# Two-layer gMLP/Fourier + window-attention backbone on eight cores: the conditioning product in four column groups of TensorE

## The edit

The stationary operand `scdup` shrinks from 128 to 32 columns (16 copies of silu(c), 16 of silu(c_ctx)). The eight chunks of a block are written to four column groups: chunk k goes to PSUM partitions 32*(k mod 4) to 32*(k mod 4)+31, so two chunks add up in each group, and four partial sums stand one under the other. VectorE copies all of it to SBUF without a bias. The four are joined later, by a selector: `sel2` (128x2) has a one in column 0 for one row of silu(c) in each group, and in column 1 for one row of silu(c_ctx); `selx` and `selg` are the two columns spread to 128x128. By channel, a product with `sel2` as the moving operand takes the place of the transpose, and VectorE adds the bias from `bT` (bias by channel). As a row, a product with `selx` or `selg` as the stationary operand is followed by a second one, of one partition, that adds the bias row `brow`.

The 24 bias DMAs that copy to 128 partitions are gone; in their place come two small ones in layer 0 (one row of 4 KB, one of 128x24 numbers) and three in layer 1.

```diff
-    scdup0, modg = b.t("scdup", [128, 8, 128]), b.t("modg", [128, D])
+    scdup0, modg = b.t("scdup", [128, 8, 32]), b.t("modg", [128, D])
...
     def ada(l, cb):
...
     for k in range(8):
-        i = e.matmul(out=P.f[z][:, 0:256], lhsT=scd_[l][:, k, :], rhs=st[:, k, :], start=k == 0, stop=k == 7)
+        g = 32 * (k % 4)
+        i = e.matmul(out=P.f[z][g:g + 32, 0:256], lhsT=scd_[l][:, k, :], rhs=st[:, k, :], start=k < 4, stop=k >= 4)
...
-        i = e.transpose(out=P.f[z][:, j * 128:(j + 1) * 128], in_=mod[:, ch * 128:(ch + 1) * 128], identity=identF[:])
+        i = e.matmul(out=P.f[z][:, 2 * j:2 * j + 2], lhsT=mod[:, ch * 128:(ch + 1) * 128], rhs=sel2[:], start=True, stop=True)
...
     z, n = take(key)
     e.wait_ge(*P.emptied(("ada", key[1], 11)))
-    e.wait_ge(*C.at("ones", 0))
+    e.wait_ge(*C.at("brow", 1 if key[1] == 0 else 4))
     e.wait_ge(P.free[z], n)
-    e.matmul(out=P.f[z][:], lhsT=onesF[p0:p0 + 1, :], rhs=mod[p0:p0 + 1, c0:c0 + 512], start=True, stop=True
+    e.matmul(out=P.f[z][:], lhsT=selg[:] if key[0] == "gc" else selx[:], rhs=mod[:, c0:c0 + 512], start=True, stop=False)
+    e.matmul(out=P.f[z][:], lhsT=selx[p0:p0 + 1, :], rhs=row[p0:p0 + 1, b0:b0 + 512], start=False, stop=True
              ).then_inc(P.full[z], 1)
...
     def ada(l, cb, dst):
-    e.wait_ge(*C.at("aw", (l, cb)))
     e.wait_ge(*P.filled(("ada", l, cb)))
-    e.tensor_tensor(out=dst, in0=P.f[z][:, 0:256], in1=adab_[l][cb % len(adab_[l])][:], op=ALU.add).then_inc(P.free[z], 1)
+    e.tensor_copy(out=dst, in_=P.f[z][:, 0:256]).then_inc(P.free[z], 1)
...
-    e.tensor_copy(out=ap(modT[l], q * 4, [[16, 2], [1, 4]]), in_=ap(P.f[z], 0, [[64, 2], [128, 4]])).then_inc(P.free[z], 1)
+    if q == 0:
+        e.wait_ge(*C.at("brow", 1 if l == 0 else 4))
+    e.tensor_tensor(out=ap(modT[l], q * 4, [[16, 2], [1, 4]]), in0=ap(P.f[z], 0, [[1, 2], [2, 4]]),
+                    in1=ap(bT_[l], q * 4, [[0, 2], [1, 4]]), op=ALU.add).then_inc(P.free[z], 1)
...
     e.tensor_copy(out=identB[:], in_=identF[:]).then_inc(*C.done("identB", 0))
+    e.tensor_reduce(out=sel2[:], in_=ap(identF, 0, [[16, 2], [32, 4]]), axis=mybir.AxisListType.X, op=ALU.add).then_inc(*C.done("selr", 0))
+    e.wait_ge(*C.at("selr", 0))
+    e.tensor_copy(out=selx[:], in_=ap(sel2, 0, [[0, 128]]))
+    e.tensor_copy(out=selg[:], in_=ap(sel2, 1, [[0, 128]])).then_inc(*C.done("sel", 0))
...
     def ada_load(l, cb, n):
-    m = len(adab_[l])
-    if cb >= m:
-        e.wait_ge(*P.emptied(("ada", l, cb - m)))
-    e.dma_start(out=adab_[l][cb % m][:], in_=bass.AP(d_ada_b, l * 3 * D + cb * 256, [[0, 128], [1, 256]])
-                ).then_inc(*C.landed("aw", (l, cb), cb % n))
```

More of the change, by code:

```diff
@@ L189, in build @@
     d_ident = din("ident", [128, 128])
-    d_ada_w, d_ada_b = din("ada_w", [2, 128, 12 * 2048]), din("ada_b", [2, 3 * D])
+    d_ada_w, d_ada_b, d_bT = din("ada_w", [2, 128, 12 * 2048]), din("ada_b", [2, 3 * D]), din("ada_bT", [2, 128, 24])
     d_win0, d_wout0 = din("w_in_ab", [128, 8 * 2560]), din("w_out_ab", [128, 8 * D])
@@ L205, in build @@
     M = Map(nc, lo, nc.sbuf_usable_end - lo)
-    identF, identB, onesF = M.t("identF", [128, 128]), M.t("identB", [128, 128], BF16), M.t("onesF", [128, 128])
+    identF, identB = M.t("identF", [128, 128]), M.t("identB", [128, 128], BF16)
+    sel2, selx = M.t("selc", [128, 2]), M.t("selx", [128, 128])
     cc, ng, sc = M.t("cc", [128, 16]), M.t("ng", [128, 16]), M.t("sc", [128, 16])
@@ L236, in build @@
     yTc = a.t("yTc", [128, 8, 256], BF16)
-    scdup0, modg = b.t("scdup", [128, 8, 128]), b.t("modg", [128, D])
+    scdup0, modg = b.t("scdup", [128, 8, 32]), b.t("modg", [128, D])
+    selg, bT0 = b.t("selg", [128, 128]), b.t("bTa", [128, 24])
     tabc = a.t("tabc", [128, 2, 512], BF16)
     gx0, gc0 = a.t("gx0", [128, D]), a.t("gc0", [128, D])
-    adab0 = [a.t("adab%d" % i, [128, 256]) for i in range(4)]
+    brow0 = a.t("brow0", [128, D])
     a = ek.again()
     awst1 = [a.t("awstl%d" % i, [128, 8, 256]) for i in range(2)]
-    scdup1 = a.t("scdupl", [128, 8, 128])
+    scdup1 = a.t("scdupl", [128, 8, 32])
     mod1, gx1 = a.t("mod1", [128, 3 * D]), a.t("gx1", [128, D])
-    adab1 = [a.t("adabl%d" % i, [128, 256]) for i in range(2)]
+    brow1, bT1 = a.t("brow1", [128, D]), a.t("bTb", [128, 24])
     winc = ek.again().t("winc", [128, 5, 8, 512], BF16)
@@ L316, in build @@
     on_t.append(Map(nc, r1.at - 1024, 1024).t("on1", [128, 256]))
-    awst_, scd_, adab_ = (awst0, awst1), (scdup0, scdup1), (adab0, adab1)
+    awst_, scd_, bT_ = (awst0, awst1), (scdup0, scdup1), (bT0, bT1)
     def steps_1():
@@ L466, in modT_of, with bcast @@
                 ch = q * 4 + j
-                i = e.transpose(out=P.f[z][:, j * 128:(j + 1) * 128], in_=mod[:, ch * 128:(ch + 1) * 128], identity=identF[:])
+                i = e.matmul(out=P.f[z][:, 2 * j:2 * j + 2], lhsT=mod[:, ch * 128:(ch + 1) * 128], rhs=sel2[:], start=True, stop=True)
             i.then_inc(P.full[z], 1)
-        def bcast(key, mod, p0, c0):
+        def bcast(key, mod, c0, row, p0, b0):
             z, n = take(key)
             e.wait_ge(*P.emptied(("ada", key[1], 11)))
-            e.wait_ge(*C.at("ones", 0))
+            e.wait_ge(*C.at("brow", 1 if key[1] == 0 else 4))
             e.wait_ge(P.free[z], n)
-            e.matmul(out=P.f[z][:], lhsT=onesF[p0:p0 + 1, :], rhs=mod[p0:p0 + 1, c0:c0 + 512], start=True, stop=True
+            e.matmul(out=P.f[z][:], lhsT=selg[:] if key[0] == "gc" else selx[:], rhs=mod[:, c0:c0 + 512], start=True, stop=False)
+            e.matmul(out=P.f[z][:], lhsT=selx[p0:p0 + 1, :], rhs=row[p0:p0 + 1, b0:b0 + 512], start=False, stop=True
                      ).then_inc(P.full[z], 1)
@@ L511, in pe @@
             ada(0, cb)
+        e.wait_ge(*C.at("sel", 0))
         for q in range(4):
@@ L566, in pe @@
                 c0 = (D if w == "ar" else 0 if l == 0 else 2 * D) + cb * 512
-                bcast((w, l, cb), modg if l == 0 else mod1, 64 if w == "gc" else 0, c0)
+                bcast((w, l, cb), modg if l == 0 else mod1, c0, brow0 if l == 0 else brow1, 64 if l and w == "gx" else 0, cb * 512)
             elif w == "cturn":
@@ L952, in scdup_of @@
         def scdup_of(l):
-            e.tensor_copy(out=scd_[l][:, :, 0:64], in_=ap(sc, 0, [[1, 8], [0, 64]]))
-            e.tensor_copy(out=scd_[l][:, :, 64:128], in_=ap(sc, 8, [[1, 8], [0, 64]])).then_inc(*C.done("scdup", l))
+            e.tensor_copy(out=scd_[l][:, :, 0:16], in_=ap(sc, 0, [[1, 8], [0, 16]]))
+            e.tensor_copy(out=scd_[l][:, :, 16:32], in_=ap(sc, 8, [[1, 8], [0, 16]])).then_inc(*C.done("scdup", l))
         def ada(l, cb, dst):
             z, n = P.of(("ada", l, cb))
-            e.wait_ge(*C.at("aw", (l, cb)))
             e.wait_ge(*P.filled(("ada", l, cb)))
-            e.tensor_tensor(out=dst, in0=P.f[z][:, 0:256], in1=adab_[l][cb % len(adab_[l])][:], op=ALU.add).then_inc(P.free[z], 1)
+            e.tensor_copy(out=dst, in_=P.f[z][:, 0:256]).then_inc(P.free[z], 1)
         def modT_of(l, q):
@@ L1257, in vrstd @@
             e.tensor_tensor(out=s[:, 9:10], in0=s[:, 8:9], in1=mhalf[:, 0:1], op=ALU.pow).then_inc(*C.done("vrs", tag))
-        e.memset(mhalf[:], -0.5)
-        e.memset(onesF[:], 1.0).then_inc(*C.done("ones", 0))
-        e.wait_ge(*C.at("ones", 0))
+        e.memset(mhalf[:], -0.5).then_inc(*C.done("half", 0))
+        e.wait_ge(*C.at("half", 0))
         for w, k in S1:
@@ L1390, in sp @@
         e.dma_start(out=ng[:], in_=d_ng.ap()).then_inc(*C.landed("consp", 0, 0))
+        e.dma_start(out=brow0[0:1, :], in_=bass.AP(d_ada_b, 2 * D, [[0, 1], [1, D]])).then_inc(*C.landed("brow", 0, 0))
+        e.dma_start(out=bT0[:], in_=d_bT.ap()[0]).then_inc(*C.landed("brow", 1, 0))
         for t in range(4):
@@ L1452, in sp @@
                 ada_load(l, cb, 4 if l == 0 else 2)
+                if l == 1 and cb == 0:
+                    e.dma_start(out=brow1[0:1, :], in_=bass.AP(d_ada_b, 4 * D, [[0, 1], [1, D]])).then_inc(*C.landed("brow", 2, 0))
+                    e.dma_start(out=brow1[64:65, :], in_=bass.AP(d_ada_b, 5 * D, [[0, 1], [1, D]])).then_inc(*C.landed("brow", 3, 0))
+                    e.dma_start(out=bT1[:], in_=d_bT.ap()[1]).then_inc(*C.landed("brow", 4, 0))
             elif w in ("wol", "wlt"):
@@ L1535 @@
 _TB = None
-KEYS = ("x", "ctx", "cc", "ng", "ngrow", "ident", "ada_w", "ada_b", "w_in_ab", "w_out_ab", "v_norm_g", "spatial_w", "spatial_b",
+KEYS = ("x", "ctx", "cc", "ng", "ngrow", "ident", "ada_w", "ada_b", "ada_bT", "w_in_ab", "w_out_ab", "v_norm_g", "spatial_w", "spatial_b",
         "tab1", "tab2", "fc", "tabc", "w_in_c", "w_out_c", "sink_logit", "final_g", "rope_cos", "rope_sin", "wmask")
@@ L1556, in host_inputs @@
         "ident": _TB["ident"], "ada_w": np.stack([cols(ada_w[0], 256), cols(ada_w[1], 256)]), "ada_b": f(inputs["ada_b"]),
+        "ada_bT": f(f(inputs["ada_b"]).reshape(2, 24, 128).transpose(0, 2, 1)),
         "w_in_ab": cols(win, 512), "w_out_ab": rows(wout),
```

## What the kernel has to compute

```python
def adaln(cond, w, b):
    m = jax.nn.silu(cond) @ w + b
    return jnp.split(m, 3, axis=-1)
...
    shift, scale, gate = adaln(c[:, None, :], ada_w[layer], ada_b[layer])
    shift_c, scale_c, gate_c = adaln(c_ctx, ada_w[layer], ada_b[layer])
    h = rms_norm(x, norm_g[layer]) * (1.0 + scale) + shift
...
    x = x + gate * y
```

## Baseline

| | |
|---|---|
| median of 3 runs | 1413.77 us (1411.69 to 1415.47) |
| the profiled execution, its time | 1412.41 us |
| span of its slowest core (core 0) | 1410.9 us |
| spans of the other cores | 1386.5 to 1403.2 us |
| mean granted clock of TensorE, core 0 | 0.943 |
| TensorE busy with matmuls, core 0 | 1288.8 us, 91% of the span |
| VectorE, ScalarE, GpSimd busy | 57%, 47%, 30% |
| blocks of conditioning (L458) | 24, each of 16 matmul records |

### Its profile

One profiled execution on the slowest core, in us unless ns is written; L12 is line 12 of the kernel. 1 busy time (PEld: TensorE's weight loads), 2 busy tenths in 40 slices (PEclk: granted clock), 3 DMA queues, 4 the chain that ended last, 5 costly groups with the idle time before them and its releaser, 6 DMA issues.

```text
span 1410.9 us, 31148 instructions; the slowest of 8 cores (1386.5 to 1410.9 us)
## 1 busy us (share of the span) xinstructions
PE 1288.8 (91%) x9596; PEld 709.8 (50%) x9596; DVE 809.0 (57%) x1643; ACT 665.0 (47%) x1149; POOL 429.0 (30%) x565
## 2 busy tenths in 40 slices
PE   4887999979999796779999999999999999999985
PEld 3633455536664344634555555555555555555543
DVE  0345216642324342736777777777777777777763
ACT  1142113312121213515666666666767666666774
POOL 0014106612123521013334243333333343433321
PEclk9777779989999997989999999999999999999997
DMA  9876214345563578441102120211112021202001
GB/s 270 297 255 206 95 38 143 103 116 174 164 195 100 132 139 220 161 170 46 46 31 77 46 75 33 74 48 46 61 52 71 31 76 46 76 32 76 17 32 46
DMA packets 60334, 145.16 MB, mean 103 GB/s; under 512 B 5648, under 2 KB 38032, under 8 KB 53392
## 3 DMA queue, kind: packets, MB, share of 16 engines
q1 hardware_dynamic: 59456, 137.93, 30.0%
q0 software_dynamic: 720, 5.24, 2.2%
HBM read 114.98 MB, written 33.42 MB: 105 GB/s over the span
## 4 chain that ended last, share of the span: by engine, by line
PE 79%; DMA 8%; issue 3%; DVE 3%; POOL 3%; SPq 2%; ACT 1%; DVEq 0%; POOLq 0%; ACTq 0%
PE p L726 20%; PE p L491 10%; PE p L755 10%; PE p L791 8%; PE p L707 8%; PE p L773 6%; PE p L458 5%; PE p L483 5%; DMA s_adabl<-ada_b 1%; DMA yT_scratch<-s_ya 1%; DMA xb_scratch<-s_xbo 1%; PE p L783 1%; DMA s_adab<-ada_b 1%; PE p L715 1%; PE p L735 1%
## 5 line engine op out<-in xcount | busy, mean ns | idle before, releaser
L921 ACT ACTIVATE s_PT<-p 128x512 bf16<-128x512 f32 x632 | 356.1, 600 | 195.2 <-PE p L755 184.3
L726 PE MATMUL p<-s_winc,s_hTl 128*128 128x512 bf16 x1280 | 296.5, 379 | 0.0
L1358 POOL TENSOR_TENSOR s_og<-s_on,s_sgl 128x256 bf16<-128x256 f32 x128 | 94.0, 735 | 356.8 <-DVE s_on L1230 356.8
L726 PEld LDWEIGHTS p<-s_winc,s_hTl 128*128 128x128 bf16 x1280 | 125.3, 98 | 147.6 <-issue 0.8
L491 PE MATMUL p<-s_hT,s_win 128*128 128x512 bf16 x768 | 189.8, 399 | 6.9 <-ACT s_win L800 6.0
L483 PE MATMUL p<-s_win,s_hT 128*128 128x512 bf16 x512 | 128.5, 405 | 22.5 <-DVE s_vh L1002 14.1
L1214 DVE TENSOR_TENSOR s_PT<-s_PT,s_maskb 128x512 bf16<-128x512 bf16 x248 | 126.0, 518 | 30.5 <-ACT s_PT L921 29.0
L755 PE MATMUL p<-s_qT,s_kTd 128*128 128x512 bf16 x376 | 128.5, 382 | 2.0 <-ACT s_PT L921 0.9
L707 PE MATMUL p<-s_wout,s_yTg 128*128 128x512 bf16 x504 | 122.1, 386 | 8.2 <-DMA s_yTg<-yT_scratch 8.2
L491 PEld LDWEIGHTS p<-s_hT,s_win 128*128 128x128 bf16 x768 | 76.3, 101 | 103.2 <-issue 41.1
L791 PE MATMUL p<-s_wo,s_ogT 128*128 128x512 bf16 x512 | 122.5, 383 | 1.5 <-ACT s_ogT L928 1.5
(11 more groups left out here) (171 smaller groups left out, 1972.5 us busy)
## 6 DMA issues: line engine op xcount, KB each, us to landing
s_xt<-x SPq DMA_DIRECT2D x32, 512.0 KB, 7.2
s_x1t<-x SPq DMA_DIRECT2D x32, 512.0 KB, 3.6
out<-s_x1t SPq DMA_DIRECT2D x32, 512.0 KB, 2.7
s_awst<-ada_w SPq DMA_DIRECT2D x12, 1024.0 KB, 12.5
s_awstl<-ada_w SPq DMA_DIRECT2D x12, 1024.0 KB, 6.1
s_awst<-w_in_ab SPq DMA_DIRECT2D x10, 1024.0 KB, 10.5
s_yTg<-yT_scratch SPq DMA_DIRECT2D x14, 512.0 KB, 4.9
s_winc<-w_in_c POOLq DMA_DIRECT2D x5, 1024.0 KB, 10.6
```

What stands on the lines that cost most here:

```text
L726: i = e.matmul(out=P.f[z][:], lhsT=hT1[k % 2][:, kk, :], rhs=winc[:, blk, kk, :], start=kk == 0, stop=kk == 7)
L921: e.activation(out=pt[:], in_=P.f[z][:], func=AF.Exp, scale=0.125).then_inc(P.free[z], 1)
L1358: e.tensor_tensor(out=og[t % 2][:, kh * 256:(kh + 1) * 256], in0=on_t[kh % 2][:], in1=sg1[t % 3][:, kh * 256:(kh + 1) * 256], op=ALU.mult) ...
```

## Expected

DMA engines were taken to limit the opening, TensorE 140 to 220 us. From 1412.4 us, -11 - 1.2 - 6.6 + 4.6 - 17.1 + 3.8 + 1 = -26.5 gave 1386 us, range 1366 to 1408.

## Measured

New time over old: 0.967, so faster.

The changed kernel takes 1362.46 us (median of four runs, 1362.23 to 1378.63) against 1412.73 (1408.44 to 1415.47): a ratio of 0.967, with a 95% interval of 0.9605 to 0.9735, some 50 us less. I had forecast 1386, within 1366 to 1408; the measured time lies 3.5 us under the lower end. The profiled execution took 1378.63 us, with a span of 1377.1 on core 0.

The account below looks back on a forecast made before the run.

Parts of the forecast that it names:

- The likeliest case: Inner blocks' products run two column groups at a time, 9 pass times a block: 1386 us in all, chance 0.57.
- the rival with a chance of 0.15: All four column groups run at once, 5 pass times a block: 14.6 us more gained, 1371 us, chance 0.15.
- The product: Blocks 8 to 11 of layer 0 gain 6.6 us and the 12 of layer 1 17.1, at 9 pass times each.
- The weight loads in the open: Each of a block's 16 passes pays an unhidden 0.11 us weight load, 1.76 us a block: some 1450 us, chance 0.05.
- no overlap: float32 passes of different column groups run one after the other, so inner blocks only pay: 1414 us, chance 0.14.
- The opening: Start of the kernel, up to the projections: without bias copies it gains 11 us, between bounds of 9.6 and 17.
- a copy of 128 KB for 1.2 us: In the opening each bias copy holds the DMA queue for 1.2 us; eight copies are 9.6 us.
- near 37: In the opening, block 7 would be done about 2.5 us after its landing, near 37 us in place of 54.2.
- lie under that slack: In the opening, the slower turns and three small VectorE instructions of the selectors are covered by 6 us of slack.
- The joins: Extra products in the spreads lose 4.6 us in layer 0 and 3.8 in layer 1; layer 1's turns lose 1.
- The waits of layer 1: Loads there 2.1 us earlier, TensorE 1.3 us a block earlier: taken to cancel, no change in waiting for weight blocks.
- The opening's gain given back: Casts and writes, not bytes, pace the DMA stretch up to 98 us, leaving little of the 11: 1397 us, chance 0.09.

Follow-up runs that it names:

- the full width: The changed kernel with a 128-column stationary operand and one sum over all eight chunks, new bias and joins kept: 1411.63 us, ratio 0.999.
- the kernel with early turns: The changed kernel with the first half of the opening's turns by channel moved between blocks 3 and 4: 1368.65 us, ratio 0.9759.
- two kernels with early turns: The changed kernel with half the opening's turns between blocks 3 and 4 (1368.65 us), and the same with context loads behind the last w_in_ab block (1367.61 us).
- the first four experiments: The changed kernel with neighbouring products on one group (1378.34 us), two 64-column groups (1373.75), full-width product (1411.63), and bias copies put back (1394.45).

## Afterwards

### Why the prediction was right, and where it was wrong

By the means of the undisturbed cores, the copies gone are worth -15.1 (the changed kernel against the one with copies) and the column groups -36.1 (against the full width). What the new bias and the joins cost is a remainder, full width against before without the copies: 1390.1 - 1392.0 + 15.1 = +13.2. It takes the copies to cost the same at full width, which no run shows, and the sum of -38.0 holds by construction. The rows give some 14 for the joins (below), which fits. The prediction, sorted the same way, had -12.2, -23.7 and +9.4. The direction and the signs of the three parts were right, and each came out larger. The likeliest case (0.57) was not what happened: four groups ran at once, as in the rival with a chance of 0.15 (1371 us; the sentence on the Trainium skill calls it the second rival).

**The product: the step that failed** is "Each product thus adds one pass time in place of two: 8 + 1 = 9 pass times for 16", read from "the rows' order of starts". The rows show pairs on two halves that start together in program order; they don't show that a pass on a free group must wait for an earlier one on a busy group, and it need not: with neighbours on the same group there are still four rounds (1.09 us, where 9 pass times are 1.94). A block and the way to the next product is 1.6 us in layer 1 (326.43 to 328.04 in the chain) and 1.4 in layer 0 (168.57 to 169.96). So layer 0's four blocks gain 4 x (4.20 - 1.4) = 11.2 (6.6 forecast; 9.7 measured between the marks). In layer 1, full width against the change is 101.1 - 79.7 = 21.4 us from the first block's start to the last one's end (17.1 forecast, copies aside). The rival's own working (4 to 5 pass times) gives these sizes.

**The weight loads in the open** fell: sixteen weight loads of 0.11 us would be 1.76 us one after the other, and lie within a block of 1.07. They overlap the passes, and one another. They are shorter too: in layer 1 their median is 190 ns at 128 columns, 137 at 64 and 110 at 32. (The rival's 16 ns a pass for "slower" leaves out the 1.4 us that no overlap loses by its own sum; 2.8 us over 256 passes is 11.)

**The opening: mis-sized**, 11 us forecast, 4.3 at the first projection. On the mean of cores 2 to 7 block 7 is done 9.3 us earlier (44.2 against 53.5), near the forecast; what stands behind it takes 5.0 of that back. Two terms were wrong.

The first: "a copy of 128 KB for 1.2 us" of the queue. The difference between two landings is not what the second transfer takes from the first. The eighth weight block lands only 2 us later with eight copies in the queue than without (45.5 against 43.4), where I had counted 9.6. The kernel before shows the same; its eighth block:

```profile
29.98 0.69 SPq L1366 DMA_DIRECT2D s_awst<-ada_w  x1
...
s_awst<-ada_w SPq DMA_DIRECT2D x1, 1024.0 KB, 13.2
```

It landed at 43.2, as early as without copies, so block 7 "near 37" could not come about. What TensorE gained until then is that it no longer waits for the copy behind a block, nor has 17.16 us of products to do behind the landing of block 4.

The second: the turns "lie under that slack". A product that ends 2 us after its landing leaves no slack behind it; the 6.96 us of the turns stand on the path, 4.7 more than before. In the opening a turn is 6.96 / 16 = 0.43 us, the upper bound that I had worked out and used for layer 1 alone. There it is 0.79 / 4 = 0.20. Some 3 of the 4.7 us are the clock's, by an estimate: in the kernel with early turns, core 1 does eight turns in 1.88 us with weight loads of 192 ns, as long as those of layer 1, so sixteen would take 3.8.

**The joins: right where costed.** Spreads: 1.05 to 1.12 us more each in layer 0 and 0.86 to 0.91 in layer 1, by the chain rows (1.15 and 0.95 forecast). Turns of layer 1: 4 x (0.79 - 0.44) = 1.4 (1 forecast). Between the last block and the last spread of layer 1, 5.4 us are lost against 4.8 forecast. The spreads (some 8 us), these turns and the 4.7 us of the opening's turns make some 14.

**The waits of layer 1: "I let them cancel"** held in the total: TensorE waited 10.6 us for them before and 10.1 after (core 0). But it is not because the loads gained what the product did. With the copies, the faster product would wait 19.6 on the same core. The copies' removal pays for part of the product's gain there: on the mean of cores 2 to 7, 6.1 us between the first and the last block (85.8 against 79.7). The two parts of the change need each other.

**The opening's gain given back** was a rival. Something like it shows in the two kernels with early turns, where 2.5 and 3.1 us won at the first projection were gone by block 8; its cause is open. The change itself doesn't lose its gain: it is 8.0 ahead at block 8. Where the 3.7 us between come from was not tried.

**Not foreseen: the stretch at 0.81.** The sum was made against the profiled execution of before, whose slowest core had such a stretch (a mean of 0.78 from 45 to 144, against 0.90 on core 2). Some 10 of the 50 us hang on that. What sets it off is open. In the runs up to the first four experiments it came every time in those of before and of the full width, and in 8 of the 17 with column groups. On the other chip neither the changed kernel nor the two with early turns did.

### What to carry to other kernels

A product with few distinct rows in its stationary operand wastes TensorE's columns: spread the chunks of the contraction over the column groups, which work side by side in any order, and join the partial sums once, late. Cost the join where it stands: a step that is short beside a long product is on the path once the product is short. And a landing behind another says when it came, not what it took: put the transfer in and out to know its price.

### What the runs showed of the hardware

- float32 passes on four column groups run four at once: sixteen in 1.07 us, first start to last end, against 3.45 for a full-width block; two groups take 8 rounds. A group's passes overtake another group's that stand earlier in the program.
- A turn with two moving columns goes with the clock: 32 records take 6.96 us in the opening (0.217 each) and eight 0.79 later (0.099). On core 2 the weight loads of the opening's turns have a median of 333 ns, at a granted clock of 0.55, near the level of 1.2 GHz; those of layer 1 have 192. On core 7, at 0.83, the opening's have 192 as well. Until 37 us TensorE had worked 9.67 us on core 2. (Core 0's row reads 1.00 there with loads of 333, so I go by the durations.) That the idle time the column groups leave is what slows the turns was not tried; in the full-width kernel, core 1 is at 0.63 in the turns though TensorE worked 13.14 of the 13.9 us before them.
- Copies of 128 KB between loads of 1 MB, with the DMA engines busy for 0.92 of the time, held the loads up by 2 us at most on core 0: the eighth load landed at 43.2 us with eight copies in the queue (before), at 45.5 with them (put back) and at 43.4 without. They landed 1 to 3 us behind their loads.
- A granted clock of 0.81, between the two levels of 1.2 and 2.4 GHz, held for some 150 us on two cores of a die (0 and 1 of the changed kernel, 144 to 303) while the other two had 0.95 to 1.00.
